# RWKV-7 stage of a decoder step on one core: quarter placement of 64x64 products, the half that keeps an odd chunk's inverse, and the order of one product in the recurrence

**Profiler page.** How to read it: one execution, slowest core, us unless ns; L and a number is a source line. 1 busy time by engine, 2 the same in 40 slices (tenths; PEclk the granted TensorE clock), 3 DMA queues, 4 the chain that set the end, 5 groups by cost and what they waited for, 6 DMA issues and landing times. The chain is left out here.

```text
span 1547.5 us, 31641 instructions
## 1 busy us (share of the span) xinstructions
PE 1472.6 (95%) x13452; PEld 989.4 (64%) x13452; DVE 641.6 (41%) x1489; ACT 457.6 (30%) x971; POOL 53.9 (3%) x57
## 2 busy tenths in 40 slices
PE   7999999999998998999999999999999999997998
PEld 4566675675674576767776745555868778763443
DVE  5565456455543235253443432337341111113664
ACT  4524346246232325041331411122111111112344
POOL 0000000000000000000000000001100101002110
PEclk9999999999998999999999999999999999998999
DMA  6100101101101255353453490034999999995221
GB/s 210 31 30 4 43 18 59 44 5 45 58 12 59 87 166 221 126 206 151 166 192 126 178 358 37 28 134 154 391 351 374 377 375 378 375 394 169 96 91 48
DMA packets 58881, 246.18 MB, mean 159 GB/s; under 512 B 8544, under 2 KB 19312, under 8 KB 48880
## 3 DMA queue, kind: packets, MB, share of 16 engines
q1 hardware_dynamic: 48192, 207.73, 36.2%
q0 software_dynamic: 6176, 22.02, 4.5%
q10 hardware_dynamic: 4368, 14.36, 2.4%
HBM read 209.87 MB, written 29.76 MB: 155 GB/s over the span
## 5 line engine op out<-in xcount | busy, mean ns | idle before, releaser
L535 PE MATMUL banks<-h,w 128*128 128x352 f32 (+1 forms) x528 | 173.2, 476 | 0.0
L535 PEld LDWEIGHTS banks<-h,w 128*128 128x128 f32 x528 | 96.3, 190 | 55.4 <-issue 2.6
L2302 PEld LDWEIGHTS banks<-cache,we 128*128 128x128 f32 x1088 | 123.4, 192 | 11.8 <-issue 7.2
L2302 PE MATMUL banks<-cache,we 128*128 128x96 f32 (+1 forms) x1088 | 124.7, 275 | 3.4 <-DVE cache L2640 3.4
L2640 DVE COPY cache<-banks 128x512 f32<-128x512 f32 (+1 forms) x54 | 31.6, 627 | 219.3 <-PE banks L2281 219.0
L2945 PE MATMUL banks<-we,unT 128*128 128x512 f32 x256 | 111.6, 593 | 1.4 <-DVE unT L2879 1.4
L2224 PE MATMUL banks<-cache,mixed 128*128 128x512 f32 x256 | 111.5, 593 | 1.0 <-PEq L1603 1.0
L1665 PE MATMUL banks<-h,w 128*128 128x352 f32 (+1 forms) x288 | 88.4, 469 | 0.0
L2945 PEld LDWEIGHTS banks<-we,unT 128*128 128x128 f32 x256 | 47.9, 190 | 59.3 <-issue 57.7
L2224 PEld LDWEIGHTS banks<-cache,mixed 128*128 128x128 f32 x256 | 48.0, 190 | 58.5 <-issue 58.5
L2324 PE MATMUL banks<-we,gated 128*96 128x512 f32 (+2 forms) x192 | 79.5, 595 | 0.0
(11 more groups left out here) (459 smaller groups left out, 2461.3 us busy)
## 6 DMA issues: line engine op xcount, KB each, us to landing
we<-in_weg SPq DMA_DIRECT2D x24, 1024.0 KB, 16.0
we<-in_weu SPq DMA_DIRECT2D x24, 1024.0 KB, 20.1
we<-in_wed SPq DMA_DIRECT2D x24, 1024.0 KB, 21.3
cache<-in_vcj SPq DMA_DIRECT2D x4, 5120.0 KB, 15.8
cache<-in_kcj SPq DMA_DIRECT2D x3, 5120.0 KB, 15.9
cache<-in_weg SPq DMA_DIRECT2D x8, 1024.0 KB, 15.8
cache<-in_weu SPq DMA_DIRECT2D x8, 1024.0 KB, 19.2
cache<-in_wed SPq DMA_DIRECT2D x8, 1024.0 KB, 19.9
```

Source lines behind the costliest of these rows:

```text
L535: mm = pe.matmul(out[:, 0:w], w3[:, KIND[q], kd, :], g.uT[:, kd, a:a + w], start=(kd == 0), stop=(kd == KD - 1))
L2302: mm = pe.matmul(bank[6 + u % 2][:, 128 * (2 * a + f):128 * (2 * a + f) + CAPS[e]], weights[load_of[e] % NW][a][:, k, 128 * f:128 * f + 12 ...
```

**Old kernel.**

- time, median of 3 runs (lowest to highest): 1549.78 us (1547.73 to 1550.18)
- profiled execution: its own span: 1547.5 us
- PE busy (share of the span): 1472.6 us (95%)
- VectorE (DVE) busy: 641.6 us (41%)
- ScalarE (ACT) busy: 457.6 us (30%)
- granted TensorE clock, 40 slices, tenths: 9 in 38 of the slices, 8 in two
- mean HBM rate over the span: 155 GB/s

**Computes.**

```python
def _wkv_step(S, inp):
    r_t, w_t, k_t, v_t, a_t, b_t = inp
    sa = jnp.einsum('bhvk,bhk->bhv', S, a_t)
    S = S * w_t[:, :, None, :] + sa[..., None] * b_t[:, :, None, :] + v_t[..., None] * k_t[:, :, None, :]
    y = jnp.einsum('bhvk,bhk->bhv', S, r_t)
    return S, y

def _rwkv7(P, shift_state, wkv_state, ...):        # P: 1024 prompt rows and 8 x 8 sample rows
    ...
    tup = tuple(jnp.moveaxis(t, 1, 0) for t in (r_h, d_h, k_h, v_h, -kk, kk * a_h))
    S_fin, ys = lax.scan(_wkv_step, wkv_state.astype(jnp.float32), tup)
    ...
```

**Modification.** It places the products of A and of its transpose, the turned factor and the weights (`wt`) so that successive chunks use all four quarters, in place of the two on the diagonal. For that, X, `bv` and `wt` of an odd chunk are kept with the two heads' halves exchanged (`xs`, `ts`, `qs`). `products_am` makes all transposes first and signals three times in place of two. `turned` and `wt` are made in two pieces of 8 chunks that fill banks 0 and 1 together, each copied in two ScalarE copies (before: three pieces of one bank and one copy each). The slots are reordered, 42 in place of 40. The product X times values of a step (`step_known`) is issued behind `step_state` of the step before, ahead of the inverse part between them, with a new semaphore `c_known` that an odd step waits for, since its two products come from different halves.

```diff
...
 SUBS = [(0, 6), (6, 6), (12, 5)]
-turned_piece = lambda n: (SUBS[n][0], min(SUBS[n][1], NC - SUBS[n][0]))
...
 SLOTS = [("a16",), ("start",), ("bonus", 0), ("bonus", 1), ("bonus", 2), ("turn",),
-         ("gm", 0), ("gm", 0), ("bk", 0), ("v", 0), ("z16", 0), ("turned", 0),
-         ("gm", 1), ("gm", 1), ("bk", 1), ("v", 1), ("x16", 0), ("t16", 0),
-         ("gm", 2), ("gm", 2), ("bk", 2), ("v", 2), ("z16", 1), ("turned", 1),
-         ("gm", 3), ("gm", 3), ("bk", 3), ("v", 3), ("x16", 1), ("turned", 2),
-         ("gm", 4), ("gm", 4), ("bk", 4), ("v", 4), ("bv", 0), ("bv", 1),
-         ("bv", 2), ("wt", 0), ("wt", 1), ("wt", 2)]
+         ("gm", 0), ("gm", 0), ("bk", 0), ("v", 0), ("z16", 0), ("bk", 1),
+         ("gm", 1), ("gm", 1), ("v", 1), ("bk", 2), ("x16", 0), ("t16", 0),
+         ("gm", 2), ("gm", 2), ("v", 2), ("bk", 3), ("z16", 1), ("v", 3),
+         ("gm", 3), ("gm", 3), ("turned", 0), ("turned", 0), ("x16", 1), ("bk", 4),
+         ("gm", 4), ("gm", 4), ("turned", 1), ("turned", 1), ("v", 4), ("bv", 0),
+         ("bv", 1), ("bv", 2), ("wt", 0), ("wt", 0), ("wt", 1), ("wt", 1)]
+PAIRED = ("gm", "turned", "wt")
 NS, USES = len(SLOTS), len(SLOTS) // 2
...
 qs = lambda hh, c: hs(hh if c % 2 == 0 else 1 - hh)
-xs = lambda hh, c: c - c % 2 + (c + hh) % 2 if c < NC else c
+xs = lambda hh, c: c - c % 2 + hh if c < NC else c
+ts = lambda hh, c: c - c % 2 + (c + hh) % 2
 both = lambda x: x.rearrange("p a t -> p (a t)")
...
             out = bank[x % 2]
-            if z[0] == "gm" and x % 2:
+            if z[0] in PAIRED and x % 2:
                 return
...
                 wait_read(pe, j, x - 2)
-                if z[0] == "gm":
+                if z[0] in PAIRED:
                     wait_read(pe, j, x - 1)
...
                         o = (c - c0) * CW
-                        mm = pe.matmul(out[hs(hh), o:o + CW], gm[64:128, c, hh, 0:CW], uv[64:128, c, hh, :], start=True, stop=True)
+                        mm = pe.matmul(out[qs(hh, c), o:o + CW], gm[64:128, c, hh, 0:CW], uv[64:128, c, hh, :], start=True, stop=True)
             else:
-                c0, m = turned_piece(z[1])
                 if z[0] == "wt":
-                    wait_read(pe, j, at[("turned", z[1])])
-                for c in range(c0, c0 + m):
+                    pe.wait_ge(free[0], USES * j + at[("turned", z[1])] // 2 + 1)
+                    pe.wait_ge(free[1], USES * j + at[("turned", z[1])] // 2 + 1)
+                for i in range(8):
+                    c = 8 * z[1] + i
+                    o = CW * (i // 2)
                     for hh in range(2):
-                        o = (c - c0) * CW
                         if z[0] == "turned":
-                            mm = pe.matmul(out[hs(hh), o:o + CW], ar[hs(hh), c, 0, :], g.ident[hs(hh), hs(hh)], start=True, stop=True)
+                            mm = pe.matmul(bank[i % 2][qs(hh, c), o:o + CW], ar[hs(hh), c, 0, :], g.ident[hs(hh), hs(hh)], start=True, stop=True)
                         else:
-                            mm = pe.matmul(out[hs(hh), o:o + CW], wt[hs(hh), c, :], xa[j % 2][hs(hh), xs(hh, c), :], start=True, stop=True)
+                            mm = pe.matmul(bank[i % 2][hs(hh), o:o + CW], wt[qs(hh, c), c, :], xa[j % 2][qs(hh, c), xs(hh, c), :], start=True, stop=True)
+                made = 2
             mm.then_inc(s["b_slot"], made)
...
             group(19)
+            group(20)
...
             pe.wait_ge(s["v_ev"], 3 * j + 2)
+            for c in range(NC):
+                for hh in range(2):
+                    mm = pe.matmul(bank[MB[hh]][qs(hh, c), CW * (c // 2):CW * (c // 2) + CW], bk[hs(hh), c, 0, :], ar[hs(hh), c, 0, :], start=True, stop=True)
+            mm.then_inc(s["b_am"], 1)
             for sub in range(2):
...
                     for hh in range(2):
-                        pe.matmul(bank[EB[sub]][hs(hh), CW * i:CW * i + CW], ar[hs(hh), c, 0, :], bk[hs(hh), c, 0, :], start=True, stop=True)
-                        o = CW * (xs(hh, c) - 8 * sub)
-                        mm = pe.matmul(bank[MB[sub]][hs(hh), o:o + CW], bk[hs(hh), c, 0, :], ar[hs(hh), c, 0, :], start=True, stop=True)
+                        mm = pe.matmul(bank[(EB, OB)[i % 2][sub]][qs(hh, c), CW * (i // 2):CW * (i // 2) + CW], ar[hs(hh), c, 0, :], bk[hs(hh), c, 0, :],
+                                       start=True, stop=True)
                 mm.then_inc(s["b_am"], 1)
...
                     for hh in range(2):
-                        mm = pe.matmul(bank[(EB, OB)[i % 2][sub]][qs(hh, c), o], alow[hs(hh), c, :], x[hs(hh), xs(hh, c), :], start=True, stop=True)
+                        mm = pe.matmul(bank[(EB, OB)[i % 2][sub]][hs(hh), o], alow[qs(hh, c), c, :], x[qs(hh, c), xs(hh, c), :], start=True, stop=True)
             else:
...
                     for hh in range(2):
-                        mm = pe.matmul(bank[(EB, OB)[xs(hh, c) % 2][sub]][hs(hh), o], xb[qs(hh, c), c - c % 2 + hh, :], zb[qs(hh, c), c, :], start=True, stop=True)
+                        mm = pe.matmul(bank[(EB, OB)[hh][sub]][qs(hh, c), o], xb[hs(hh), ts(hh, c), :], zb[hs(hh), c, :], start=True, stop=True)
             mm.then_inc(s["b_" + kind], 1)
...
+        def step_known(j, c):
+            x = xa[j % 2]
+            for hh in range(2):
+                mm = pe.matmul(bank[hh][0:64, 0:E], x[qs(hh, c), xs(hh, c), :], bv[qs(hh, c), c, :], start=True, stop=False)
+            if c % 2:
+                mm.then_inc(s["c_known"], 1)
+
         def step_u(j, c):
             x = xa[j % 2]
-            for hh in range(2):
-                pe.matmul(bank[hh][0:64, 0:E], x[hs(hh), xs(hh, c), :], bv[hs(hh), c, :], start=True, stop=False)
+            if c % 2:
+                pe.wait_ge(s["c_known"], NC // 2 * j + c // 2 + 1)
             if c < NC:
...
                 pe.wait_ge(s["b_init"], 2 * j + 2)
+            step_known(jp, 0)
             parts(2)
...
                 step_state(jp, c)
+                if c + 1 < NCH:
+                    step_known(jp, c + 1)
                 parts(1)
...
                         end = act.activation(to, b[64 * i:64 * i + 64, 0:128 * to.shape[1]].rearrange("p (c x) -> p c x", x=128), ACT.Copy)
+            elif z[0] == "bv":
+                c0, m = SUBS[z[1]]
+                end = act.activation(bv[:, c0:c0 + m, :], b[:, 0:m * CW].rearrange("p (c x) -> p c x", c=m), ACT.Copy)
             else:
-                c0, m = SUBS[z[1]] if z[0] == "bv" else turned_piece(z[1])
                 if z == ("turned", 0) and j:
                     act.wait_ge(g.c_outs, 32 * j)
-                end = act.activation((bv if z[0] == "bv" else wt)[:, c0:c0 + m, :], b[:, 0:m * CW].rearrange("p (c x) -> p c x", c=m), ACT.Copy)
+                for o in range(2):
+                    act.activation(wt[:, 8 * z[1] + o:8 * z[1] + 8:2, :], bank[o][:, 0:4 * CW].rearrange("p (c x) -> p c x", c=4),
+                                   ACT.Copy).then_inc(free[o], 1)
+                return
             end.then_inc(free[x % 2], 1)
...
                 slot_out(0, ("turn",))
-            elif n in (4, 7, 10, 13, 16):
-                slot_out(0, ("bk", n // 3 - 1))
+            elif n == 4:
+                slot_out(0, ("bk", 0))
+                slot_out(0, ("v", 0))
+            elif n == 5:
+                slot_out(0, ("bk", 1))
+            elif n in (7, 10):
                 slot_out(0, ("v", n // 3 - 1))
-            elif n in (5, 11, 14):
-                slot_out(0, ("turned", (5, 11, 14).index(n)))
+                slot_out(0, ("bk", n // 3))
+            elif n == 11:
+                slot_out(0, ("v", 3))
+            elif n == 14:
+                slot_out(0, ("bk", 4))
+            elif n in (13, 16):
+                slot_out(0, ("turned", n // 3 - 4))
...
             if own:
-                side(("turned", 0))
+                side(("bk", 1))
             if ahead:
...
             if own:
-                side(("bk", 1))
                 side(("v", 1))
+                side(("bk", 2))
             if ahead:
...
             if own:
-                side(("bk", 2))
                 side(("v", 2))
+                side(("bk", 3))
             if ahead:
...
             if own:
-                side(("turned", 1))
+                side(("v", 3))
             if ahead:
...
             if own:
-                side(("bk", 3))
-                side(("v", 3))
+                side(("turned", 0))
             if ahead:
...
             if own:
-                side(("turned", 2))
                 side(("bk", 4))
+                side(("turned", 1))
                 side(("v", 4))
...
                 side(("wt", 1))
-                side(("wt", 2))
             if j == J - 1:
...
             x = xa[j % 2]
+            two = lambda y, sub: y[:, cs(sub), :].rearrange("p (m o) t -> p m o t", o=2)
+            over = lambda b, c0: g.banks[:, b:b + 2, c0:c0 + 4 * CW].rearrange("p o (m t) -> p m o t", t=CW)
```

(13 more changed lines are left out.)

**Predicted.** TensorE at full granted clock was taken as the limit; 4.0 us per pair removed, 16 us for four, less 8 us of new waiting gives 8 us, taken as 7: 1543 us, from 1536 to 1549 us.

**After the run.** The edit hardly moved the run time (+0.47%).

The changed kernel takes 1557.49 us (1553.24 to 1559.8, 4 runs), the kernel before 1549.42 us (1547.73 to 1550.18, 4 runs): a ratio of 1.0047, 95% interval 1.0028 to 1.0065. It is slower by 0.5%. In a second comparison on another occasion the same kernel had 1559.0 us beside 1550.16 us, ratio 1.0056 (1.0030 to 1.0082).

A forecast was written before the change was run, and what follows sets the result against it.

The forecast's parts named there:

- the 7 us of the forecast: Whole kernel: 16 us removed less 8 us given back, 8 us, taken as 7 because some first-pair turned products run in gaps.
- The A products take 2.0 us less per pair: A products of a pair, on four quarters: 1.9 us in place of 3.9 us for 128 instructions, 2.0 us less.
- The turned factor and the weight product take 1.0 us less each per pair: Turned factor and weight product, 64 instructions per pair each, about 30 ns on two quarters: 1.0 us less for either.
- 2 us of new waiting per pair, 8 us in all: Weight product fills both banks and waits twice for ScalarE to empty them; next A products wait for the v copy.
- at the full granted clock: Where the change acts: TensorE taken as the limit, at full granted clock and busy over nine tenths of the time.
- The value product of a step is only moved: TensorE has the same work, so I count 0: Recurrence steps: issuing the values product earlier leaves TensorE the same work, so it was counted as 0 us.
- The way to the other side: Slower outcome, chance 0.08: `bv` hits same quarters twice running, new semaphore, 0.2 us in 51 steps, bank waits; 1554 us.
- the main case: Whole kernel: the expected outcome, 1543 us, with faster by over 0.2% given a chance of 0.74.

**Why the prediction was wrong.**

The forecast was 1543 us from 1549.8; the change measured 1557.5 us. The main cause is TensorE's clock. The weight product fills two banks at once, so TensorE waits for ScalarE's copies twice just before the A products, and in 6 of 12 traced places (three pairs in each of four traces; the last pair in all four) its granted clock is then at half (1.2 GHz in place of 2.4) over exactly the products that were to gain. Making the same products in single pieces, which takes back these waits and puts these products on two quarters at a time again, gave 1550.8 us beside 1559.0 us for the changed kernel, at a mean granted clock of 0.990 for 0.985; span times granted clock is the same for both, 1534.1 and 1533.6 us, so the gain is clock. The second cause is the moved values product (X times the values of a step, now issued behind the state products of the step before), which alone made the kernel before slower by 4.7 us of medians (1554.7 beside 1550.05, interval 0.01% to 0.44%), at an unchanged mean clock of 0.989. Without the first cause the change only broke even with the kernel before (1550.8 beside 1550.2 us); it did not gain the 7 us of the forecast.

- "The A products take 2.0 us less per pair": the mechanism was right at full clock. From the first A product to the projection it was 2.02 us for 3.89. But where the clock was at half it was 3.2 to 3.5 us, and in one pair of two traces 3.84 us at full clock with a stop of 1.55 us in it.
- "The turned factor and the weight product take 1.0 us less each per pair": right, 8.4 us less for all (11.2 us for 19.6).
- "2 us of new waiting per pair, 8 us in all": right in size, 8.1 us more (8.5 for 0.4), but only 5.6 of it are the waits of the weight product for its two banks; 1.8 us ahead of `bv` stay with single pieces. The waits already used up the 8.4 us of the two products, and the stretch ahead of the A products became 0.9 us longer. This step failed by what it left out: the forecast began with "at the full granted clock" and kept it as given, and priced a wait at its own length alone. In one pair of the changed kernel, in the 2 us ahead of the A products TensorE was busy for 0.74 us, and in the next two stretches of 2 us the granted clock was 0.55 and 0.60. In single pieces TensorE was busy for all of those 2 us and the clock stayed at 1.00. From the first A product of a pair to the first product of the recurrence that updates the state this is 1.2 to 1.5 us per pair, 3.9 us in the three pairs where traces can be compared. The rest of the 8.2 is not traced to a place: 1.5 us lie in the third pair's steps, where other stops and half-clock stretches come and go in every kernel. The mean clocks say that it is clock as well, but not why it fell there.
- "The value product of a step is only moved: TensorE has the same work, so I count 0": this step failed outright. The work is the same, its neighbours are not: this term was not 0 but about 4 us. Taken out of the run of 64x64 products and set between a 128x64 and a 128x128 product, it adds one change of shape per step. A step beside attention products grew from 2.45 to 2.59 us, three steps beside inverse parts from 5.91 to 6.05 us; in the changed kernel, whose odd chunks have exchanged halves, to 6.12 us. Moved only where 64x64 products follow, it left the kernel at 1549.5 us beside 1550.05. The Trainium skill, TensorEngine Tiling (Array Packing), section Tiling Modes, says that changing the tiling mode, not just the tile, drains TensorE; the traces agree, with 0.14 to 0.15 us for the extra change.
- The price of the exchanged halves was not in the sum. An odd step's two products come from different halves and the second must wait for the first. With the values product back in its own step, odd steps took 2.73 us where even ones took 2.45, and the kernel 1558.95 us: the move only exchanges this wait for the shape change.
- The way to the other side was named in part: it gave 1554 us through `bv` hitting one quarter twice, the semaphore and 0.2 us per step. `bv` took 9.7 us before and after, so that part was wrong; the steps and the bank waits were right as places, but in the main case the steps stood at nothing and the waits only at their own length.
- The prediction counted four quarters as the whole gain. With the A products in the new layout but on two quarters at a time they took 3.0 us at full clock, between 3.9 and 2.0, so half of the gain came from the new order of the products and their banks; the 1559.3 us of this kernel can't be told from the changed kernel's 1557.5 and 1559.0.

By the Trainium skill's page TensorEngine Tiling (Array Packing), section Performance Considerations, tiling makes TensorE faster but not the emptying of PSUM, so that the copies may become the bottleneck after a fourfold speedup. The case agrees in part: on four quarters the weight product went from 9.4 to 5.6 us and the waits ahead of it from 0 to 5.6, but here the waits come with filling both banks at once, and no run has this product on four quarters without that.

**What to carry to other kernels.**

Price a faster product together with the copy that empties its bank, and then look at what TensorE does in the microseconds around it: short waits that seem to cancel the gain can also take the clock from the stretch behind them. When moving a small product, count the changes of product shape in the order that results; keep products of one shape in one run. Before two operands are moved to another half, look for the accumulation that then spans both halves. And compare the mean granted clock of whole executions before a difference is put down to work or waits.

**What the hardware showed that was not expected.**

- A change between 64x64 products and 128-row products cost about 0.15 us on TensorE, with no waiting engine in the records.
- Two waits of 0.58 and 0.82 us within 2.5 us were followed by a granted clock of about half over the next products in 6 of 12 places, and in none of 12 places of the kernels without them. That the waits are what lowers it rests on the run with single pieces, which also puts these products back on two quarters; no run added such waits alone, and what decides between full and half clock behind the same waits stays open.
- A stop of 1.55 us was followed by products at a granted clock of 1.00, and a stop of 1.89 us in another kernel by a clock of 0.51: the length of one stop does not tell what the clock will do.
- At full clock the A products, 128 instructions on 64x64 tiles, took 3.89 us where two products in a row used one quarter, 3.01 us where two quarters took turns, 2.02 us with four.
- Where two products that add into one result come from different halves of the rows and the second waits for the first, it started 0.39 us behind it; from one half it was 0.16 us.
- A stop of 1.4 to 2.1 us without a releaser, ending between 425 and 430 us of the span, stood in every trace, the one of before included; its cause was not tested.
